# TensorE turns a pair's probabilities before an older pair's values, and ScalarE rounds the next weights before it copies swapped quarters

## What was changed

ScalarE's loop over the rotary units rounds the next unit of weights as soon as the buffer is free, ahead of its wait for `halves` and the four copies. In the attention, TensorE's loop issues the two turns of pair `pair - 2` ahead of the values of pair `pair - 3`. No instruction is added or taken away.

```diff
@@ project, ScalarE
                 with act.Fori(0, N_ROPE // 2):
                     for s in range(2):
                         ring.wait_used(act, s)
+
+                        ring.round_unit(act, s)
                         act.wait_ge(halves_used[s], 1)
                         act.sem_inc(halves_used[s], -1)
                         for q in range(4):
                             nc.scalar.activation(halves[32 * q:32 * q + 32, s, :], banks[s][32 * (q ^ 1):32 * (q ^ 1) + 32, :],
                                                  ACT.Copy).then_inc(halves_in[s], 1)
-                        ring.round_unit(act, s)
@@ attend, TensorE
                 for pair in range(PAIRS + 3):
                     if pair < PAIRS:
                         score(pair)
-                    if pair >= 3:
-                        value(pair - 3)
                     if 2 <= pair < PAIRS + 2:
                         turn(2 * (pair - 2))
                         turn(2 * (pair - 2) + 1)
+                    if pair >= 3:
+                        value(pair - 3)
```

## The program it belongs to

```python
def hybrid_layer(x, mem, positions, w_in, ...):
    qa, ka, va, qb, kb, vb, qm, gate_pre = jnp.split(x @ w_in, offsets, axis=-1)
    qa = rope(qa.reshape(b, s, 16, 64), positions)      # rotary: halves of a head are swapped
    ka = rope(ka.reshape(b, s, 4, 64), positions)
    ya = sliding_window_gqa_sinks(qa, ka, va, sinks)                   # branch A, window 128
    yb = chunked_relpos_attention(qb, kb, vb, rel_bias, positions)     # branch B, up to 512 keys
    ym = memory_cross_attention(qm, mk, mv)                            # branch M, 256 memory tokens
    merged = sum of sigmoid(gate_i) * (y_i @ w_br_i)
    x = layer_norm(ALPHA * x + merged @ w_out, ln1_g, ln1_b)
    return layer_norm(ALPHA * x + peer_ffn(x, w_query, sub_keys, u_tab, v_tab), ln2_g, ln2_b)
```

## Baseline

| what | before |
|---|---|
| device time, median of 3 (lowest to highest) | 3964.01 us (3961.06 to 3964.55) |
| the profiled execution's own time | 3961.88 us |
| its span in the profile | 3960.1 us |
| busy in the span: TensorE, VectorE, ScalarE, GpSimd | 84%, 63%, 22%, 44% |
| busy in 200 to 250 us, projection of the first layer: TensorE, VectorE, ScalarE, GpSimd | 50.00, 1.81, 12.17, 19.16 us |
| busy in 300 to 350 us, attention of the first layer: TensorE, VectorE, ScalarE, GpSimd | 38.30, 43.29, 35.98, 23.59 us |
| granted TensorE clock, mean | 0.946 of full speed |

### Profiler output for the unedited kernel

How to read it: one execution, slowest core, us unless ns; L and a number is a source line. 1 busy time by engine, 2 the same in 40 slices (tenths; PEclk the granted TensorE clock), 3 DMA queues, 4 the chain that set the end, 5 groups by cost and what they waited for, 6 DMA issues and landing times. The chain is left out here.

```text
span 3960.1 us, 37374 instructions
## 1 busy us (share of the span) xinstructions
PE 3328.9 (84%) x11184; PEld 1858.0 (47%) x11184; DVE 2499.1 (63%) x6526; ACT 886.1 (22%) x2448; POOL 1745.1 (44%) x1323
## 2 busy tenths in 40 slices
PE   8987998999777877787779789989998777777776
PEld 5776886444333333333357678844443333333332
DVE  4336325777777777777650742287677777778775
ACT  2445221111111111111132633211111111111111
POOL 1334444344545445545424344434445454545452
PEclk9999998999999889999999999989999999999998
DMA  6221224999999999999922222279999999999997
GB/s 227 90 85 54 95 92 172 391 411 413 421 421 421 420 411 421 414 407 421 421 99 90 69 70 95 90 292 407 406 421 421 421 421 412 421 419 413 413 415 308
DMA packets 193826, 1218.96 MB, mean 308 GB/s; under 512 B 20576, under 2 KB 26736, under 8 KB 61696
## 3 DMA queue, kind: packets, MB, share of 16 engines
q0 software_dynamic: 147456, 1073.81, 65.8%
q1 hardware_dynamic: 43856, 135.90, 10.1%
q10 hardware_dynamic: 2352, 7.34, 0.5%
HBM read 1211.95 MB, written 9.48 MB: 308 GB/s over the span
## 5 line engine op out<-in xcount | busy, mean ns | idle before, releaser
L1280 POOL DMA_INDIRECT uv_ring<-uv_tab,idx_all x1024 | 1254.3, 1225 | 1375.6 <-PE psum L1567 1261.6
L1397 DVE CUSTOM_DVE_ANT_0 uv_ring<-uv_ring,x 128x1024 f32<-128x1024 f32 x1024 | 1234.0, 1223 | 574.2 <-DMA uv_ring<-uv_tab,idx_all 573.7
L1566 PE MATMUL psum<-uv_ring,diag 128*128 128x512 f32 x2048 | 1143.9, 642 | 452.1 <-ACT diag L1528 452.1
L1567 PE MATMUL psum<-uv_ring,diag 128*128 128x512 f32 x2048 | 1108.0, 624 | 0.0
L1566 PEld LDWEIGHTS psum<-uv_ring,diag 128*128 128x128 f32 x2048 | 396.4, 203 | 1026.3 <-ACT diag L1528 618.4
L1567 PEld LDWEIGHTS psum<-uv_ring,diag 128*128 128x128 f32 x2048 | 413.1, 202 | 536.9 <-issue 536.9
L1528 ACT ACTIVATE diag<-ident,weight 128x128 f32<-128x128 f32 x1024 | 341.2, 392 | 512.4 <-PE psum L1567 258.8
L1520 ACT ACTIVATE th<-z_in 128x4 f32<-128x4 f32 (+1 forms) x262 | 53.5, 204 | 1544.7 <-DVE z_in L1402 1544.6
L546 POOL TENSOR_TENSOR w_lo<-raw_mw,w_hi 128x1024 fp32r<-128x1024 f32 x96 | 230.0, 2396 | 325.5 <-POOLq L545 325.5
L1546 PE MATMUL psum<-xT,wq 128*128 128x512 f32 (+2 forms) x576 | 250.8, 554 | 13.5 <-DMA wq<-w_q 10.3
L546 POOL TENSOR_TENSOR y_lo<-raw_w,y_hi 128x1024 fp32r<-128x1024 f32 x56 | 134.4, 2400 | 227.2 <-POOLq L545 227.2
(11 more groups left out here) (203 smaller groups left out, 3638.0 us busy)
## 6 DMA issues: line engine op xcount, KB each, us to landing
raw_mw<-w_merge SPq DMA_DIRECT2D x96, 512.0 KB, 3.4
raw_w<-w_proj SPq DMA_DIRECT2D x56, 512.0 KB, 3.3
wq<-w_q SPq DMA_DIRECT2D x36, 576.0 KB, 8.0
uv_ring<-uv_tab,idx_all POOLq DMA_INDIRECT x1024, 16.8
wm<-w_mem SPq DMA_DIRECT2D x4, 2048.0 KB, 22.9
bias_rows<-bias_row ACTq DMA_DIRECT2D x1, 5120.0 KB, 20.7
bias_odd<-bias_rows SPq DMA_DIRECT2D x2, 2048.0 KB, 8.6
bias_even<-bias_rows SPq DMA_DIRECT2D x2, 1536.0 KB, 7.4
```

The lines of the kernel that those rows point to most:

```text
L1280: nc.gpsimd.indirect_dma_start(ring[:, slot, :], None, uv_rows, bass.IndirectOffsetOnAxis(ap=idx_all[:, unit, k:k + 1], axis=0)).then_inc( ...
L1397: done = mark(nc.vector.tensor_tensor_reduce(u, u, tokens, 1.0, 0.0, ALU.mult, ALU.add, z[:, g % 2, k:k + 1]))
L1566: pe.matmul(acc(tile, 0), d, v[:, 0:512], start=False, stop=last)
L1567: pe.matmul(acc(tile, 1), d, v[:, 512:1024], start=False, stop=last).then_inc(row_free, 1)
```

## A guess before measuring

TensorE was taken to bound the projection, a ring of waits the attention. Rounding first, 6.6 us in all, and turning first, 1 us a layer, gave likeliest 3955.5 us, range 3948 to 3963.

## Timing with the edit

New time over old: 0.9988, so close to no change.

The changed kernel takes 3960.57 us (median of 20 runs, 3953.08 to 3963.74) beside 3964.93 us for the kernel before (20 runs, 3961.06 to 3968.59). The ratio is 0.9988, 95% interval 0.9982 to 0.9993: faster by 4.4 us, by 2.8 to 7.1 us over the interval.

The account below looks back on a forecast made before the run.

Parts of the forecast that it names:

- the two gains in the sum: Rounding first in the projection's rotary stage, net 3.3 us a layer; turning first in the attention, 1 us a layer.
- The returning weight buffer: Rotary loop: copies, rounding, subtraction and hand-overs take about 6.8 us against 5.46 covered; rounding first leaves about 4.4.
- the bank: Rotary loop: rounding, copies, VectorE's two products and TensorE's wake-up make about 5.75 us, so a pair costs about 11.2.
- the loop's saving: Rotary loop: four weight-buffer returns inside it save 1.1 us each, 4.4 us a layer.
- The exit gives 1.06 us back: Rotary loop's exit: TensorE, already idle 4.79 us for the last bank, idles 1.06 us longer.
- The rounding's part: Projection's rotary stage: rounding first saves net 3.3 us a layer, 6.6 in all, all on the path.
- Turning first: Attention: turns ahead of values fill part of TensorE's wait for ScalarE's copies, 1 us a layer.
- The 10.6 us that the forecast went by: Attention: TensorE's wait, of about 103 us, before the wide branch's values for ScalarE's copies of turned probabilities.
- this ring: Attention: the waits through copies, values, turns and exponential keep their length in either order; no size given.
- VectorE limits what turning first can gain: Attention: VectorE is 87% busy and gives little back, so 1 us a layer is expected.
- The normalizing could hold up values: Attention: values stand behind the turn's wait for GpSimd; 0.35 us more per 56 pairs, about 3977 us; slower overall 0.07.

## Review

### Why the forecast gain was about twice the measured one

The main cause of the measured 4.4 us is the rounding, moved ahead of the quarter copies. With the rounding moved alone the kernel took 3958.90 us beside 3964.36 (ratio 0.9986, interval 0.9977 to 0.9995); with the turns moved alone 3963.86 (0.9999, 0.9990 to 1.0008). The forecast was a gain of 8.5 us, to 3955.5; the direction and the range (3948 to 3963) held, and the median of 3960.57 lies in it. That the range held owes as much to its width of 15 us as to the sum: of the two gains in the sum one was too large and the other did not come. The chances leant to a gain of over 0.2% (0.52, against 0.41 for a change within 0.2%); the measured 0.12% is within 0.2%.

- **The returning weight buffer was the loop's limit, and now the bank is: right.** Pairs of rotary tiles started 12.30 us apart and now start 11.31 us apart. The four quarter copies (2.44 us) no longer stand ahead of the rounding, so the split weights are ready 1.76 us before TensorE can use them, and TensorE starts 0.45 us after VectorE has read the bank. The forecast was 11.2 us. It took the loop's saving for 4.4 us a layer; measured from the first to the last rotary tile it is 3.95 (54.70 to 50.75 us).
- **The exit gives 1.06 us back: right, but not all of it.** TensorE's stall at the end of the loop grew from 4.79 to 5.83 us. The step that failed is that the sum ends there. Behind the stall TensorE runs at a granted clock of 0.50 (1.2 GHz), its products 0.43 us apart instead of 0.23. From the first product to the first that the next one follows at the short distance, this slow stretch lasted 3.0, 5.6, 5.3 and 3.0 us in the four projections with the rounding last, and 5.6, 4.0, 5.6 and 5.7 us in four with the rounding first (the whole change and the rounding alone). The means differ by 1.0 us, of which about half is lost time: some 0.5 us a layer, though with four of each that is an estimate. The Trainium skill's page "TensorE: Matmul & The Clock Gate", section "HAM oscillation — how this bites in real kernels", says that a wait between tiles can leave the next tile at the slow clock; the 0.50 behind the stall agrees.
- **The rounding's part, 3.3 us a layer forecast, measured 2.4.** The projections with the rounding last take 160.07 us on average (159.49, 160.65, 160.65, 159.47), those with it first 157.68 (157.85, 157.17, 157.78, 157.93). Twice 2.4 is 4.8 us, close to the measured 4.4. By steps: 3.95 saved in the loop, 1.06 given back in the stall (the mean of both layers), about 0.5 in the slow stretch.
- **The stall drives the slow products, and both can be removed.** When TensorE waited at the exit for the first bank only and made a tile before it waited for the second, the clock stayed at 1.00 and the kernel, with the whole change in it, took 3941.74 us beside 3964.36 (0.9945). Its two projections are 8.1 and 7.3 us shorter than with the change alone.
- **Turning first would save 1 us a layer: wrong.** The traces show no gain. TensorE's wait for ScalarE's copies of turned probabilities moved from the values (19.1 us in the first layer) to the turns and stayed as large (18.7). The 10.6 us that the forecast went by were one of three rows of this wait, 17.7 us together in the same layer. Turns that come earlier free nothing: ScalarE's copy of the next first group waits for the values, since it overwrites what they read, and the values now wait for both turns. The forecast had this ring right (its length does not change) and then allowed a gain all the same. In the stages without a second stretch at a reduced clock, the first to the last pair take 94.41 and 94.48 us with values first and 94.45 to 94.75 us in five stages with turns first.
- **VectorE limits what turning first can gain: not borne out.** The forecast let VectorE's 87% limit the gain. With 12.9 us of its work taken away and turns first the same distance shrank by 0.6 us, and the order still made no gain. That the ring through ScalarE's copies is what holds it is read from the waits; no run shortened the ring itself.
- **The normalizing could hold up values: did not happen.** The turns' wait for GpSimd was 1.2 us with values first and 1.7 with turns first.

### What to carry to other kernels

Where a buffer's way back is longer than the other buffer's work, put what the way back needs first, and then count what the delayed work does at the loop's exit, where nothing covers it and the clock can fall as well. Reordering two steps that lie in one ring of waits moves the wait to another line of the profile; sum a wait over all lines that have it before calling it gone. An engine without idle time is not yet the limit: take some of its work away and see whether the steps shorten.

### What the runs showed of the hardware beyond that

A GpSimd fill held up a VectorE copy for its whole length. Timeline of the kernel with VectorE relieved and turns first, at the start of the attention:

```profile
249.06 6.92 POOL L985 MEMSET y_lo<- 128x8192 f32 x1 [8.48 <-POOLq L596]
...
249.10 6.91 DVE L887 COPY sink_l<-sink_b 128x16 f32<-128x16 f32 x1 [0.33 <-PEq L596]
```

The same copy of 128x16 in the kernel before:

```profile
251.32 0.17 DVE L886 COPY sink_l<-sink_b 128x16 f32<-128x16 f32 x1 [0.32 <-PEq L596]
```

It took 6.91 us instead of 0.17, and the stage started 6.7 us later; this ate more than the 0.6 us that the relief gave behind it. The Trainium skill's page "SBUF — State Buffer", section "Who interferes with whom", says that a VectorE copy in a two-port mode and a GpSimd instruction lock each other out for a whole instruction. The trace agrees: the copy ends with the fill, at 256.0; which mode it ran in stands in no row.

The changed kernel freed VectorE of a like wait. Its addition at the end of a rotary tile, in the kernel before and then in the kernel after:

```profile
107.62 2.44 DVE L710 TENSOR_TENSOR projT<-straight,crossed 128x512 f32 x1 [0.34 <-DVEq L708]
```

```profile
106.15 0.69 DVE L711 TENSOR_TENSOR projT<-straight,crossed 128x512 f32 x1 [0.34 <-DVEq L709]
```

With the rounding last it started while GpSimd's subtraction ran and ended 0.54 us behind it, 2.42 to 2.47 us long in all 20 tiles; with the rounding first the two do not overlap, and it takes 0.69 us. That the subtraction held it is read from these times. The kernel gained nothing by it, since the bank comes back before the addition; but a long busy time in a profile can be a wait.

The slow stretch behind an idle TensorE is not of one length. After stalls of 4.8 us in the kernel before it lasted 3.0 us in the first layer and 5.6 us in the second, at the same place of the program, and the attention shows a second such stretch in some layers and not in others. It took 113.44 and 110.73 us in the two layers of the kernel before, so one profile does not show a change of 2 us in this stage.
